# Down weights of a mixture of experts issued from ScalarE's queue instead of SyncE's

**Profile.** The page is one execution under the profiler, slowest core; times in us unless marked ns, Lnnn a source line. Parts: engine busy times, 40 slices in busy tenths (PEclk is TensorE's granted clock), DMA queues, the critical chain, the costliest instruction groups (busy, mean ns, idle before and its releaser), DMA issues.

```text
span 1362.4 us, 16471 instructions
## 1 busy us (share of the span) xinstructions
PE 1291.1 (95%) x6024; PEld 595.6 (44%) x6025; DVE 481.1 (35%) x1020; ACT 186.6 (14%) x378; POOL 15.6 (1%) x48
## 2 busy tenths in 40 slices
PE   5999999999998999999999999999999986999997
PEld 3876866778752333333333333333333321333332
DVE  1032665332143333334343343333433332334333
ACT  2101222332021001100010000010001000001001
POOL 0000000110000000000000000000000000000000
PEclk9999999999999999999999999999999997999999
DMA  9757675316677999999999999999999999399994
GB/s 366 276 202 264 235 245 185 124 62 250 237 288 283 428 427 429 430 427 429 430 428 428 430 428 428 388 428 430 427 429 430 428 428 429 151 431 430 427 429 181
DMA packets 55983, 477.55 MB, mean 351 GB/s; under 512 B 4863, under 2 KB 4948, under 8 KB 28308
## 3 DMA queue, kind: packets, MB, share of 16 engines
q1 hardware_dynamic: 55652, 476.11, 85.0%
q10 hardware_dynamic: 304, 1.06, 0.2%
HBM read 476.10 MB, written 1.05 MB: 350 GB/s over the span
## 4 chain that ended last, share of the span: by engine, by line
PE 75%; DMA 15%; DVE 5%; issue 2%; ACT 1%; SPq 1%; DVEq 0%
PE bank L1517 25%; PE bank L1553 15%; PE bank L1231 12%; DMA down_ring<-in_w_down 11%; PE bank L1351 4%; PE bank L1222 4%; PE bank L1506 3%; DMA gu_ring<-in_w_gu 3%; PE bank L1484 2%; PE bank L1414 2%; DMA gu_ring<-in_w_ada 2%; DVE scratch L1044 1%; ACT scratch L675 1%; DVE scratch L1051 1%; DVE scratch L1049 1%
## 5 line engine op out<-in xcount | busy, mean ns | idle before, releaser
L1517 PE MATMUL bank<-gu_ring,scratch 128*64 128x512 f32 x2048 | 462.8, 599 | 8.6 <-issue 8.0
L1517 PEld LDWEIGHTS bank<-gu_ring,scratch 128*64 128x64 f32 x2048 | 143.5, 138 | 294.5 <-issue 293.1
L1553 PE MATMUL bank<-down_ring,scratch 128*64 128x512 f32 x1024 | 233.8, 598 | 28.0 <-DVE scratch L1051 16.1
L1231 PE MATMUL bank<-gu_ring 128*128 128x256 f32 x768 | 172.0, 382 | 0.4 <-issue 0.4
L1231 PEld LDWEIGHTS bank<-gu_ring 128*128 128x128 f32 x768 | 144.4, 190 | 22.6 <-issue 2.0
L1553 PEld LDWEIGHTS bank<-down_ring,scratch 128*64 128x64 f32 x1024 | 70.0, 136 | 148.8 <-issue 139.9
L671 ACT ACTIVATE scratch<-bank 128x512 f32<-128x512 f32 x32 | 19.1, 597 | 693.1 <-PE bank L1517 693.1
L1039 DVE TENSOR_TENSOR scratch<-bank,bgu 128x512 f32<-128x512 f32 x32 | 22.1, 692 | 250.9 <-PE bank L1484 250.9
L1021 DVE TENSOR_TENSOR xres<-xres,bank 128x512 f32<-128x512 f32 x132 | 81.8, 681 | 34.1 <-PE bank L1506 34.1
L1484 PEld LDWEIGHTS bank<-ident,scratch 128*128 128x128 f32 x392 | 41.1, 141 | 79.5 <-ACT scratch L671 26.0
L1476 PE MATMUL bank<-xn,onehot 128*64 128x512 f32 x264 | 69.6, 605 | 0.0
(11 more groups left out here) (256 smaller groups left out, 749.2 us busy)
## 6 DMA issues: line engine op xcount, KB each, us to landing
gu_ring<-in_w_gu SPq DMA_DIRECT2D x128, 2048.0 KB, 22.9
down_ring<-in_w_down SPq DMA_DIRECT2D x64, 2048.0 KB, 16.4
gu_ring<-in_w_in SPq DMA_DIRECT2D x32, 1024.0 KB, 7.8
gu_ring<-in_w_ada SPq DMA_DIRECT2D x20, 1024.0 KB, 8.0
down_ring<-in_w_ada SPq DMA_DIRECT2D x4, 1024.0 KB, 10.2
gu_ring<-in_w_pa SPq DMA_DIRECT2D x4, 1024.0 KB, 6.4
gu_ring<-in_w_pb SPq DMA_DIRECT2D x4, 1024.0 KB, 6.3
gu_ring<-in_w_o SPq DMA_DIRECT2D x4, 1024.0 KB, 9.8
```

Of the source, the lines that this page charges most:

```text
L1231: last = M(dst[:, b * T:(b + 1) * T], group_chunk(group, kt // 4)[:, kt % 4, cols], hT[:, kt, :], start=kt == 0, stop=kt == KT - 1)
L1517: last = M(bank[f // 2][64 * a:64 * a + 64, :], xT[:, kt % 4, kt // 4, :], gu_ring[:, 8 * half + kt, f * 512:(f + 1) * 512], start=kt == 0 ...
L1553: last = M(bank[7][64 * a:64 * a + 64, :], act_sb[:, kt % 4, kt // 4, :], down_ring[:, kt // 2, (kt % 2) * D + a * 512:(kt % 2) * D + (a + ...
```

**Old kernel.**

- median of 3 runs: 1366.0 us (1365.35 to 1369.93)
- the profiled execution's own time: 1364.33 us
- its span: 1362.4 us
- TensorE busy: 1291.1 us, 95%
- VectorE busy: 481.1 us, 35%
- ScalarE busy: 186.6 us, 14%
- queue that carries the weights: 476.11 MB
- gate/up loads (128), down loads (64): 2 MB each, 22.9 and 16.4 us from issue to landing

**Computes.**

```python
def expert_block(args):
    xe, eid = args
    gu = xe @ w_gu[eid] + b_gu[eid]          # w_gu: 32 x 1024 x 2048, 8.4 MB an expert
    g, u = jnp.split(gu, 2, axis=-1)
    g = jnp.minimum(g, SWIGLU_LIMIT)
    u = jnp.clip(u, -SWIGLU_LIMIT, SWIGLU_LIMIT)
    act = (u + 1.0) * (g * jax.nn.sigmoid(SWIGLU_ALPHA * g))
    return act @ w_down[eid] + b_down[eid]   # w_down: 32 x 1024 x 1024, 4.2 MB an expert
```

**Patch.** ScalarE issues the down weights of item i+1 at the end of its own work for item i, each half once TensorE has used that half of item i. SyncE issues gate/up loads alone, without `TOGETHER`. The down weights of item 0 stay with SyncE. Sizes, places and waits of the loads are the same.

```diff
+        def load_down(eng, expert, a):
+            eng.dma_start(down_ring[:, 2 * a:2 * a + 2, :].rearrange("p s n -> p (s n)"),
+                          w_down[0, bass.ds(expert, 1), a * 4 * P:(a + 1) * 4 * P, :]
+                          .rearrange("a (p r) n -> p (a r n)", r=4)).then_inc(down_in[a], 16)
...
-            def load_item_down(item):
-                for a in range(2):
-                    sp.wait_ge(down_used, item * 2 + (a - 1))
-                    load_down(item, a)
-
             load_item_gu(2, 0)
-            load_item_down(1)
-            with sp.Fori(1, TOGETHER // 2) as n:
+            with sp.Fori(1, PAIRS - 1) as n:
                 load_item_gu(n * 2 + 1, 1)
-                load_item_down(n * 2)
                 load_item_gu(n * 2 + 2, 0)
-                load_item_down(n * 2 + 1)
-            load_item_down(TOGETHER)
-            load_item_gu(TOGETHER + 1, 1)
-            load_item_down(TOGETHER + 1)
-            with sp.Fori(TOGETHER // 2 + 1, PAIRS) as n:
-                for half in range(2):
-                    load_item_gu(n * 2 + half, half)
-                    load_item_down(n * 2 + half)
+            load_item_gu(NE - 1, 1)
...
+            def next_down(item):
+
+                for a in range(2):
+                    act.wait_ge(down_used, item * 2 + (a + 1))
+                    load_down(act, item + 1, a)
+
...
-            with act.Fori(0, NE) as n:
+            with act.Fori(0, NE - 1) as n:
                 further_passes(act, n, further)
                 expert(n)
+                next_down(n)
+            further_passes(act, NE - 1, further)
+            expert(NE - 1)
```

More of the change, by code:

```diff
@@ L61 @@
 PAIRS = NE // 2
-TOGETHER = NE // 2
 R_C, R_N1, R_N2, R_ADA, R_SUB, R_LQ, R_LK, R_END = 0, 8, 16, 24, 72, 73, 74, 75
@@ L375, in load_gu @@
                              .rearrange("a (p r) n -> p (a r n)", r=2)).then_inc(slot_in[first], 16)
[L377 to L380, removed]
             for kt in range(KT):
@@ L392, in _ @@
                     for a in range(2):
-                        load_down(0, a)
+                        load_down(sp, 0, a)
                     load_gu(1, 1, 0)
```

**Estimate beforehand.** Transfers were taken to bound the expert stage up to item 24's last gate/up pair, TensorE the rest. 7.4 us lost less 3.2 us won made 4 us later, 1370 us; range 1363.5 to 1374.5 us.

**Outcome.** About level: a run takes 0.24% more time than it did.

The changed kernel takes 1369.95 us (median of 20 runs, 1365.4 to 1374.9), the kernel before 1365.99 us (20 runs, 1363.64 to 1369.93). The ratio is 1.0024, interval 1.0014 to 1.0034: slower by 4 us or a quarter of a per cent, small but clear of noise. The profiled execution has a span of 1368.0 us, against 1362.4 us.

A forecast was written before the change was run, and what follows sets the result against it.

The forecast's parts named there:

- the rate of the transfers would not change: Up to item 24: transfers busy all the time at about 428 GB/s, so bytes ahead of its last gate/up pair count.
- 3.2 us are won where SyncE's queue stood behind a down load at item 16: Stretch from 840 us, where the order changes: 405 instead of 428 GB/s over 60 us, 1.4 MB, a 3.2 us gain.
- both queues share evenly: Ahead of item 24's last gate/up pair: even sharing puts about 3.2 MB of down weights first, 7.4 us lost.
- the last load of item 24 is the place that counts: Last gate/up pair of item 24, landing at 1103.9 us: behind it the chain is TensorE's to the end.
- ScalarE's issues cost nothing: End of ScalarE's work for each item: its two down issues fall in idle time and cost nothing.
- the longer idle stretch behind the further pass: Later transfer stall behind the further pass: it lies under TensorE's work, so removing it gives nothing.
- The alternative: While both queues are full, gate/up keeps nearly all bandwidth; the 3.2 us stay gained, 1362.8 us; faster had chance 0.12.

**Why the prediction was right.**

The kernel got slower by 4.0 us, 1370 us was forecast, and the main cause of that is this: the transfers already ran almost without a pause, and the separate queue let about 3.3 MB of down weights go ahead of gate/up weights that TensorE was waiting for. Until the last gate/up weights of item 24 landed, the changed kernel had moved 388.06 MB, the kernel before 384.52. That is 8.3 us at 428 GB/s. Some 4 us were won before that, most of them where one queue had stood still, so these weights came 4.25 us later. Behind that point TensorE's own work sets the time, so nothing catches it up. With SyncE issuing the down weights in turn again from item 18 on, and nothing else undone, the kernel had moved 384.69 MB there and took 1362.9 us.

Point by point:

- That the rate of the transfers would not change, and only their order would count: right. From 500 to 1080 us every stretch read moved 427 to 429 GB/s in both kernels, but for the one stop of the kernel before.
- That 3.2 us are won where SyncE's queue stood behind a down load at item 16: right. That stretch went from 405 to 428 GB/s, and the kernel with the down weights back on SyncE from item 18 on, which keeps this gain without the cost, is 3.7 us faster than the one before (1362.9 against 1366.64 us).
- That both queues share evenly and some 3.2 MB of down weights get ahead, 7.4 us: right in kind and nearly in size. The queues moved 2.44 and 2.41 MB in the same 11.3 us; 3.34, 3.29 and 3.26 MB of an item's down weights went ahead of the last gate/up load that TensorE waited for, in the traces of three executions with this order. All that was moved ahead is a little more, 3.54 MB, 8.3 us.
- That the last load of item 24 is the place that counts: right for the kernel before and for the first trace of the changed one. In a second trace of the changed kernel TensorE waited last for item 23's, at 1080.5 us, and item 24's came in time, with 2.18 MB too much ahead of it. The delay of the work behind was alike, 5.9 and 6.2 us at the start of item 24's down weights.
- That ScalarE's issues cost nothing: right. In the trace ScalarE issues at 1089.72 us, right after TensorE's use of the half that makes room (until 1089.55 us), and its next activation is only at 1110.96 us. With ScalarE serving 17 of the 31 items the kernel was faster than before, not slower.
- That the longer idle stretch behind the further pass would give nothing: right. It is smaller now (336 GB/s from 1140 to 1200 us instead of 273), and the items behind it still take 27.8 us each.
- Not in the prediction: the waits for gate/up weights reach into TensorE's clock. After the wait of 2.9 us ahead of item 24's last load, the next 12 matmuls took 4.46 us instead of 2.80, 1.7 us more. The transfers also lost 0.6 us at 440 us, in the first item, where 357 instead of 410 GB/s moved, and won 1.0 us by a first item that began earlier in that execution.
- Nor was it in the prediction that the further pass behind item 24 does not always take the same time. From the start of item 24's down weights to the start of item 26, 71.5 us passed in the profiled execution of the kernel before and 71.4 in that of the changed one, but 73.8 in a second one of the changed kernel and 67.9 in a kernel in which SyncE issues the down weights again from item 26 on, at mean granted clocks of 0.88, 0.88, 0.83 and 0.95 from 1120 to 1190 us. That spread is larger than the effect itself, so the cause rests on the medians of many runs and on the bytes ahead of the wait, not on the end of one trace.

That 1370 us was met to the microsecond is in part luck. The two profiled executions lie 5.7 us apart (1364.33 and 1370.01 us): 4.25 us by the later weights and 1.7 us by the clock, less 0.2. The medians lie 4.0 us apart, as that execution of the kernel before was 1.7 us faster than its median. The forecast put 7.4 us where 8.3 were measured and nothing for the clock.

The alternative, that gate/up would keep nearly all the bandwidth and the 3.2 us remain (1362.8 us), fell with the even split. Its time is what the kernel takes once the down weights are back in line from item 18 on: 1362.9 us.

What failed were forecasts for two experiments. Issuing the first half of each item's down weights 4.2 us later, with the second half, cut the excess ahead of item 24's last gate/up load from 3.54 to 2.31 MB, as expected, but the kernel took 1374.2 us and not 1368. 3.4 us of that were a new pause of the transfers in the first item, and another 3.4 us a later start of the first item, before the edit acts; what set that later start stays open. With the first item left as it was the kernel took 1371.6 us, where 1368 was expected again.

**What to carry to other kernels.**

Where transfers are busy all the time, ask of a second queue not whether it frees the first one but what it lets overtake: here two full queues split the bandwidth evenly (2.44 and 2.41 MB in 11.3 us), and weights that are needed last take half of it from weights that are needed next. Keep one queue in the order of need for the stretch that ends in the last wait for data, and use the second queue only where the first would stand still behind a load that can't start yet; here both together gave 1362.9 us, less than the order of either kernel (1366.6 and 1370.0 us). To find such a cost, compare the bytes moved until the last wait of TensorE that the end hangs on, not the bandwidth, which was the same but for one stop. Look first which item waits last: it can change from one execution to the next.

**What the runs showed of the hardware that was not expected.**

The Trainium skill says (DMA: Bandwidth & Descriptors, Issuing engines are not separate DMA queues) that DMAs of several engines interleave on the same 16 DMA engines, and that issuing from several saves only the sequencer's time for issuing. The first half is what the traces show. The second holds for the bandwidth, 428 GB/s either way; here the order of arrival moved the time as well, by +4.0 us with the down weights of items 1 to 31 on ScalarE's queue and by -3.7 us with those of items 1 to 17.

TensorE's granted clock is touched by waits of a few us. The windows of the changed kernel around the last wait (PEclk is the third number from the end):

```profile
1100.00:1105.00 5.00, 5.00 (x26) 1.50 (x22) 0.72 (x2) 0.00 (x0) 0.00 (x0) 1.00 0.99 423
1105.00:1110.00 5.00, 2.08 (x10) 0.67 (x10) 0.00 (x0) 0.00 (x0) 0.00 (x0) 0.91 1.00 426
1110.00:1115.00 5.00, 5.00 (x22) 1.47 (x20) 1.12 (x2) 0.60 (x1) 0.00 (x0) 0.74 1.00 426
```

The engine stood still from 1105.23 to 1108.16 us, and the mean clock fell from 1.00 to 0.91 and 0.74, that is, it spent part of the time at the lower of its two levels, 1.2 GHz instead of 2.4. The 12 matmuls behind that wait took 4.46 us; behind the wait of the kernel before at the same place, which was only 0.6 us, they took 2.80 us. Not every wait does this: the changed kernel's trace has three more waits of 2.5 to 2.8 us, behind which the 12 matmuls took 2.79, 4.34 and 2.80 us, and with the first half of the down weights issued 4.2 us later, those behind four waits of 1.9 us took 2.80 us three times and 4.12 us once. The further pass at 1120 to 1190 us, with its many short waits, ran at a mean clock of 0.83 to 0.95 in seven traces. The spread of the times points the same way, without proving it: of the 20 runs of the changed kernel, the one with the lowest mean clock (0.980) took 1374.9 us and the one with the highest (0.994) 1367.1 us.
